# A decoder step on one core: the small work of the projection jobs dealt out behind three of their quarters instead of one

**Trace summary.** The page is one execution under the profiler, slowest core; times in us unless marked ns, Lnnn a source line. Parts: engine busy times, 40 slices in busy tenths (PEclk is TensorE's granted clock), DMA queues, the critical chain, the costliest instruction groups (busy, mean ns, idle before and its releaser), DMA issues.

```text
span 605.6 us, 12108 instructions
## 1 busy us (share of the span) xinstructions
PE 574.4 (95%) x4470; PEld 469.6 (78%) x4470; DVE 400.9 (66%) x926; ACT 277.7 (46%) x604; POOL 151.6 (25%) x196
## 2 busy tenths in 40 slices
PE   4999999988999999999999999999999999999995
PEld 1488785765775987786776768998999999998784
DVE  0454126969879546887866764888676787857963
ACT  6242236043221435766657653455735454533443
POOL 1226450360350437553653440000000000000130
PEclk9899999999899989999999999999999999999998
DMA  8991731331442355001301305531424315085012
GB/s 313 384 350 24 267 138 59 119 79 52 149 121 85 103 159 159 2 1 32 110 2 40 102 1 140 145 104 32 146 65 139 71 57 153 1 296 166 0 37 112
DMA packets 52426, 68.39 MB, mean 113 GB/s; under 512 B 5089, under 2 KB 34969, under 8 KB 52208
## 3 DMA queue, kind: packets, MB, share of 16 engines
q1 hardware_dynamic: 49744, 56.85, 30.9%
q10 hardware_dynamic: 1808, 6.34, 3.0%
q0 software_dynamic: 816, 4.43, 1.8%
HBM read 63.02 MB, written 6.66 MB: 115 GB/s over the span
## 4 chain that ended last, share of the span: by engine, by line
PE 69%; DVE 15%; ACT 5%; issue 4%; SPq 3%; DMA 2%; POOL 1%; DVEq 0%; ACTq 0%; POOLq 0%
PE psum L1030 8%; PE psum L1248 8%; PE psum L1032 7%; PE psum L1031 7%; PE psum L1309 6%; PE psum L1571 5%; PE psum L1539 5%; PE psum L1494 5%; PE psum L1409 3%; PE psum L1056 2%; PE psum L1164 2%; DVE tab L2447 2%; SPq L826 2%; DVE w_lo L2123 2%; DVE w_lo L2127 1%
## 5 line engine op out<-in xcount | busy, mean ns | idle before, releaser
L940 POOL TENSOR_TENSOR w_lo<-stage,w_hi 128x1024 fp32r<-128x1024 f32 (+2 forms) x22 | 44.2, 2010 | 107.7 <-ACT w_hi L1717 107.7
L1717 ACT ACTIVATE w_hi<-stage 128x1024 fp32r<-128x1024 f32 (+2 forms) x38 | 37.0, 974 | 73.4 <-PE psum L1032 38.4
L1030 PE MATMUL psum<-w_hi,hT_hi 128*128 128x512 f32 (+3 forms) x192 | 69.7, 363 | 0.3 <-issue 0.3
L1031 PE MATMUL psum<-w_hi,hT_lo 128*128 128x512 f32 (+3 forms) x192 | 67.5, 351 | 0.0
L1032 PE MATMUL psum<-w_lo,hT_hi 128*128 128x512 f32 (+3 forms) x192 | 67.4, 351 | 0.0
L1021 POOL TENSOR_TENSOR y<-y,final_g 128x512 f32<-128x512 f32 (+1 forms) x5 | 7.8, 1584 | 211.4 <-ACT merged L2010 211.4
L1890 ACT ACTIVATE prob<-psum,softmax_stats 128x384 f32<-128x384 f32 (+2 forms) x96 | 49.4, 528 | 7.8 <-DVE softmax_stats L2324 7.7
L1001 POOL TENSOR_SCALAR prob<-prob,softmax_stats,gates 128x384 f32<-128x384 f32 (+2 forms) x64 | 38.8, 621 | 24.2 <-DVE softmax_stats L2371 24.1
L1030 PEld LDWEIGHTS psum<-w_hi,hT_hi 128*128 128x128 f32 x192 | 37.4, 195 | 9.4 <-issue 3.3
L2324 DVE CUSTOM_DVE_ANT_0 psum<-psum,tab 128x128 f32<-128x128 f32 (+5 forms) x78 | 34.5, 490 | 12.6 <-PE psum L1494 8.5
L1032 PEld LDWEIGHTS psum<-w_lo,hT_hi 128*128 128x128 f32 x192 | 37.3, 194 | 4.4
(11 more groups left out here) (386 smaller groups left out, 1526.7 us busy)
## 6 DMA issues: line engine op xcount, KB each, us to landing
stage<-in_w_in SPq DMA_DIRECT2D x10, 1024.0 KB, 5.7
stage<-in_w_ada SPq DMA_DIRECT2D x8, 1024.0 KB, 10.0
stage<-in_w_in SPq DMA_DIRECT2D x10, 512.0 KB, 5.9
tab<-in_w_in SPq DMA_DIRECT2D x4, 1024.0 KB, 5.6
staging<-in_x_prompt ACTq DMA_DIRECT2D x4, 512.0 KB, 5.5
cached<-in_cache_nsa_kv SPq DMA_DIRECT2D x32, 64.0 KB, 2.3
stage<-in_cache_nsa_kv SPq DMA_DIRECT2D x16, 128.0 KB, 2.2
stage<-in_state_nsa_win_kv SPq DMA_DIRECT2D x2, 1024.0 KB, 6.6
```

What stands on the lines that cost most here:

```text
L940: last = pool.tensor_tensor(dst, src, hi.bitcast(F32), ALU.subtract)
L1030: mm(out, left[0], right[0], start=first, stop=False, skip_group_check=True)
L1031: mm(out, left[1], right[0], start=False, stop=False, skip_group_check=True)
L1717: last = A(dst, src, ACT.Copy)
```

**Starting point.**

- Time, median of 3 runs (range): 606.21 us (606.16 to 606.89)
- Profiled execution: its own time, its span: 608.25 us, 605.6 us
- TensorE busy: 574.4 us (95% of the span)
- VectorE, ScalarE, GpSimd busy: 400.9, 277.7, 151.6 us
- TensorE busy in 60 to 100, 100 to 140, 140 to 180, 180 to 220 us: 38.67, 36.63, 38.38, 37.90 us of 40 each
- Granted TensorE clock in the same four stretches: 1.00, 1.00, 0.96, 0.96
- Longest waits of TensorE in 60 to 235 us: for `w_lo` of GpSimd; for `rT` of ScalarE; for issue: 2.0; 1.4; 1.2 us
- `split_hi` of 128x1024 on ScalarE in the timeline: 1.06 us

**Computes.**

```python
h, gate_ada = ada_norm(x, c, norm_g, w_ada, b_ada)       # silu(c) @ w_ada + b_ada gives shift, scale, gate
f, nsa_rows, win_rows, dsa_rows, idx_rows = in_projection(h, w_in, pos)   # h @ w_in, columns split, rope
ctx = nsa_context(nsa_rows, cmp_pe, cmp_w1, cmp_w2)      # silu(blocks @ w1) @ w2 for compressed keys and values
# DSA indexer: relu(idx_q . idx_k) weighted by idx_w, summed over heads, then the topk of each row
score = jnp.einsum('bths,bth->bts', jax.nn.relu(dots), idx_w) * (IDX_HEADS ** -0.5)
_, sel = lax.top_k(jnp.where(causal[None], score, NEG), topk)
# then compressed, selected and window attention, gated attention over sel, two up projections, merge, w_out
```

**Modification.** The small work of a job is divided into three parts, which TensorE does behind quarters 0, 1 and 2. ScalarE does in each third first the split, then its share of that third's small work. VectorE does selection rounds ahead of most thirds' small work (and behind two of them), in other numbers per job than before but with the same sum. In `LOADS` the compression weights (`cmpw`) go behind the job's second weight load, and the modulation weights (`ada`) take their place, so the slots of jobs 3 and 4 have other tenants; the second gather of cached rows goes ahead of `("ada", 5, 0)`.

```diff
 def _plan_aux():
...
-    for kind, n, e in (("mod", (4, 0), "a"), ("qi", 0, "a"), ("modT", (4, 0), "v"), ("qi", 1, "v"), ("ki", 0, "a"),
-                       ("si", 0, "v")):
-        add(1, kind, n, e)
...
+    add(1, 0, ("mod", (4, 0), "a"))
+    add(1, 1, ("qi", 0, "a"), ("qi", 1, "v"), ("ki", 0, "a"), ("si", 0, "v"))
+    add(1, 2, ("modT", (4, 0), "v"), *dots(1))
+    add(2, 0, ("ikT", 0, "a"), ("ikT", 1, "v"), ("sdots", 0, "a"))
+    add(2, 1, ("ssum", 0, "v"), ("cmpT", 0, "v"), ("cmpT", 1, "a"), ("k", SLC, "a"), ("kn", SLC, "v"), *dots(2))
+    add(2, 2, *dots(3))
+    add(3, 0, ("mod", (4, 1), "a"), *queries(PLAIN, range(4)), ("qs", PLAIN, "v"))
+    raw, q = raws(0), queries(ROT, range(4))
+    add(3, 1, ("modT", (4, 1), "v"), q[0], raw[1], raw[0], q[1], raw[2], raw[3])
+    add(3, 2, q[2], q[3], ("qs", ROT, "v"), ("hid", 0, "a"))
+    raw, q = raws(1), queries(DSAQ, range(4))
+    add(4, 0, ("mod", (5, 0), "a"), ("ck", 0, "v"), q[0], q[1])
+    add(4, 1, ("modT", (5, 0), "v"), q[2], raw[1], raw[0], q[3], raw[2], raw[3])
+    add(4, 2, ("qs", DSAQ, "v"), ("hid", 1, "a"))
+    add(5, 0, ("selx", 0, "a"), ("selx", 1, "a"), ("cvp", 0, "v"), ("cvs", 0, "a"))
+    add(5, 1, ("mod", (5, 1), "a"), ("grow", 0, "v"), ("grow", 1, "v"))
+    add(5, 2, ("modT", (5, 1), "v"), ("k", WIN, "a"), ("kn", WIN, "v"))
...
-    for job, extra in ((1, [("ada", 4, 0)]), (2, []),
-                       (3, [("cmpw", 0, 0), ("ada", 4, 1)]),
-                       (4, [("cmpw", 1, 0), ("ada", 5, 0)]), (5, [("ada", 5, 1)])):
-        LOADS.extend([("w", job, 0), *extra, ("w", job, 1)])
+    for job, first, second in ((1, [("ada", 4, 0)], []), (2, [], []),
+                               (3, [("ada", 4, 1)], [("cmpw", 0, 0)]),
+                               (4, [("ada", 5, 0)], [("cmpw", 1, 0)]), (5, [("ada", 5, 1)], [])):
+        LOADS.extend([("w", job, 0), *first, ("w", job, 1), *second])
...
-CACHED_BEFORE = [("w", 1, 1), ("w", 3, 0), ("cmpw", 1, 0)]
+CACHED_BEFORE = [("w", 1, 1), ("w", 3, 0), ("ada", 5, 0)]
...
-                    if q == 0 and job < G0:
-                        aux(job)
+                    if q < 3 and job < G0:
+                        aux(job, q)
...
             for job in range(G0):
-                aux(job)
-                for n in before_evac(job):
+                for third, n in enumerate(before_evac(job)):
                     split_hi(n)
+                    aux(job, third)
                 read_tiles(job)
...
+            AHEAD = {(2, 0): (1, 4), (2, 1): (1, 5), (2, 2): (1, 5), (3, 0): (1, 2), (3, 1): (2, 4), (3, 2): (2, 4),
+                     (4, 0): (2, 1), (4, 1): (3, 2), (4, 2): (3, 1), (5, 0): (3, 2), (5, 1): (3, 3), (5, 2): (3, 2)}
+            BEHIND = {(3, 2): (2, 7), (4, 2): (3, 2)}
             for job in range(G0):
-                aux(job)
-                if job == 2:
-                    rounds(1, 16)
-                elif job == 3:
-                    select_samples()
-                    rounds(2, 4)
-                elif job > 3:
-                    rounds(3, 4)
+                for third in range(3):
+                    if (job, third) in AHEAD:
+                        rounds(*AHEAD[job, third])
+                    aux(job, third)
+                    if (job, third) == (4, 2):
+                        select_samples()
+                    if (job, third) in BEHIND:
+                        rounds(*BEHIND[job, third])
                 read_tiles(job)
```

More of the change, by code:

```diff
@@ L101, in _plan_aux @@
     aux = []
[L103 to L108, removed]
-    for kind, n, e in (("mod", (4, 0), "a"), ("qi", 0, "a"), ("modT", (4, 0), "v"), ("qi", 1, "v"), ("ki", 0, "a"),
-                       ("si", 0, "v")):
-        add(1, kind, n, e)
-    for kind, n, e in (("cmpT", 0, "v"), ("cmpT", 1, "a"), ("k", SLC, "a"), ("kn", SLC, "v"), ("ikT", 0, "a"),
-                       ("ikT", 1, "v")):
-        add(2, kind, n, e)
@@ L116, in _plan_aux @@
[L116 to L139, removed]
+    def add(job, part, *works):
+        aux.extend(((job, part), kind, n, e) for kind, n, e in works)
@@ new lines, in queries, with raws, dots @@
+    def queries(which, pairs):
+        return [("q", (which, j), "av"[j % 2]) for j in pairs]
+    def raws(which):
+        return [("raw", (which, n), "av"[n % 2]) for n in range(4)]
+    def dots(*tiles):
+        return [("dots", (t, h), "a") for t in tiles for h in range(4)]
+    add(1, 0, ("mod", (4, 0), "a"))
+    add(1, 1, ("qi", 0, "a"), ("qi", 1, "v"), ("ki", 0, "a"), ("si", 0, "v"))
+    add(1, 2, ("modT", (4, 0), "v"), *dots(1))
+    add(2, 0, ("ikT", 0, "a"), ("ikT", 1, "v"), ("sdots", 0, "a"))
@@ L591, in aux_last_read @@
         def aux_last_read(job):
-            return sum(x[0] <= job + 1 for x in AUX)
+            return sum(x[0][0] <= job + 1 for x in AUX)
         def job_pieces(job):
@@ L1323, in turn_tiles, with aux @@
                 return last
-            def aux(slot):
+            def aux(*slot):
                 for i, (at, kind, n, _) in enumerate(AUX):
@@ L2217, in aux @@
                         continue
-                    if kind == "ck":
-                        rounds(2, 8)
-                    elif kind == "cvp":
-                        rounds(2, 4)
-                        rounds(3, 4)
                     dve.wait_ge(aux_done, i + 1)
@@ L2250, in rounds @@
             def rounds(t, count):
+                own()
                 for _ in range(count):
```

**Effect.** Change in run time: +2.8%.

| | before | after |
|---|---|---|
| Time, median (range) | 606.28 us (606.16 to 606.89) | 623.8 us (623.48 to 625.15) |
| Ratio, 95% interval | | 1.0284 (1.0255 to 1.0313) |
| Profiled execution: its time, its span | 608.25 us, 605.6 us | 623.53 us, 621.6 us |
| First matmul of job 1 to first of the stage behind job 5 | 54.28 to 229.06: 174.78 us | 54.14 to 245.56: 191.42 us |

What follows compares the result with a forecast made beforehand. TensorE was taken to bound the projection jobs. 18 us lost to new waits, 3 to 5 us won back, so about 13 us more: 619 us, 8 times in 10 between 610 and 626; slower 0.85.

Steps and rivals of the forecast that it cites:

- The mechanism of the forecast: Jobs 3, 4, 5: ScalarE's quarter 2 split awaits the second weight load, TensorE stands three items later; 18 us in all.
- the three waits: TensorE's waits in jobs 3, 4 and 5 behind ScalarE's split of quarter 2: some 6.5, 6 and 5.5 us.
- a gain of 3 to 5 us: Projection jobs: the amount won back, set against 18 us lost.
- 4 to 6 us: Projection jobs: won back from TensorE's waits between small items and perhaps a little of the 0.96 clock.
- The 1.5 us for ten more changes between large and small matmuls: TensorE in the projection jobs: a cost of about 1.5 us, taken off the 4 to 6 us won back.
- a wait for job 3's first weight: Job 2's last third: dots wait behind that weight's split, eating up the gain from removing the 2.0 us `w_lo` wait.
- a little of the clock: Projection jobs: perhaps a little of the 0.96 clock won back, within the 4 to 6 us.
- The way to the other side: Second loads leave several microseconds sooner as GpSimd splits quarter 1 earlier; no new wait, about 601 us; faster 0.12.

**Why the prediction was right, and which of its terms were off.**

**The main cause, shown.** The kernel is slower because ScalarE does each third's weight split before it empties TensorE's banks, and the split stands for a weight load that has not landed. With ScalarE's small work put back ahead of the split, and nothing else, the kernel took 610.13 us (1.0048 of the kernel before) instead of 623.8 us (1.0284). By these ratios the order on ScalarE is worth 14.3 of 17.2 us. With it put back only in the first thirds of jobs 3, 4 and 5 the kernel took 610.7 us (1.0033). In the trace the split of job 3's quarter 2 waited 9.62 us for its load and started at 143.63 us; the copy of the modulation sum, which TensorE had finished at about 140.05 us, began behind it at 144.72 us, and TensorE stood 4.29 us with all three banks full.

The Trainium skill's page "TensorE: Matmul & The Clock Gate", section "Architectural detail: the array is 16× 32×32, not 1× 128×128", states that ScalarE's queue is strictly first in, first out. The trace agrees: the sum was ready 4.7 us before its copy began, and nothing passed the waiting split.

**The mechanism of the forecast held.** It said that the second weight loads of jobs 3, 4 and 5 would leave only when GpSimd had split quarter 1, that ScalarE would wait for them, and that TensorE would stand three items later. That is what happened, in those three places. That the sum came near (13 us slower forecast, 17.5 us measured) owes something to luck, since its terms were off in both directions: the three waits were put 6.9 us too high and a gain of 3 to 5 us was taken off that did not come, while job 2 (4.4 us of waiting) and the clock (2.0 us) were not counted as losses. The sum itself was loose too: 4 to 6 us less 1.5 us is 2.5 to 4.5 us, not 3 to 5, and 18 less 3 to 5 is 13 to 15 us. The 1.5 us for ten more changes between large and small matmuls stands on no row, and no run shows it by itself.

**The size of these waits was put too high: 18 us, measured 11.1 (4.3, 2.1 and 4.7).** The forecast let the loads leave 2.0, 1.2 and 0.8 us after the small work of their job had begun; they left 0.6 us before, 0.1 us after and 0.7 us after. In job 3 the small work began 7.4 us later than in the kernel before (138.99 against 131.59 us), and the load left only 4.8 us later than the one that had waited for the same event (138.44 against 133.62 us). The split could start 5.2, 3.75 and 4.35 us after the load's issue, not 5.7 to 5.9 (in jobs 4 and 5 from 186.06 to 189.81 and from 223.16 to 227.51 us). In job 4 TensorE's three items were also longer than priced, 3.1 us instead of 2.2.

**Job 2 was priced at nothing and cost 4.4 us of waiting.** The forecast set a wait for job 3's first weight against the old wait of 2.0 us for its low part. The old wait did go, but the new one was 4.4 us, with a slow clock behind it (0.67 of full from 122.6 to 132 us). The weight was no later than before; what is new is that TensorE's banks are emptied behind its split. Putting the old order back in that third alone gave 3.6 us (ratio 1.0224, 1.0193 to 1.0254); the wait in job 3 then grew from 4.3 to 6.4 us, since TensorE came sooner to the next late load.

**The gain of 3 to 5 us was not there.** Apart from the four new waits (15.4 us in all), TensorE idled 8.5 us in the stretch, against 9.3 us before: the old 2.0 us wait for GpSimd's low part went, one of 2.3 us at the start of job 5 came, and the rest moved. With the order put back and one late modulation load avoided, the kernel with its small work in three parts took 606.02 us, a ratio of 0.9995 (0.9968 to 1.0022). So dividing the small work neither gives nor costs anything that these runs can measure, within about 0.3%. The rival, that the three parts or the new order of loads are what costs, is left with the 0.5% that remained with the order put back. That was job 4's modulation, which the three parts put first in the job's small work: its load, behind a 20.17 us gather in the queue, had not landed, and TensorE stood 4.4 us. Moving the modulation back by a third took the time from 1.0048 to 0.9995.

**The clock was counted on the wrong side.** The forecast hoped to win back a little of the clock, which was at 0.96 in part of the stretch. Three of the new waits had a slow clock behind them, and over the stretch it fell from 0.98 to 0.96. Two windows of the kernel after, ahead of the 4.69 us wait in job 5 and behind it:

```profile
219.50:222.40 2.90, 2.90 (x25) 2.84 (x24) 2.43 (x12) 0.00 (x0) 2.01 (x5) 1.00 0.00 0
...
230.00:234.00 4.00, 4.00 (x20) 4.00 (x20) 0.04 (x1) 0.23 (x1) 0.00 (x0) 0.50 0.00 0
```

TensorE was busy throughout both, at a granted clock of 1.00 and of 0.50. From the first of the 24 matmuls of quarter 1 to the next instruction it took 5.3 us (229.69 to 234.95); the same for quarter 0 of that job, with as many matmuls, was 3.0 us (219.44 to 222.48). So that wait cost 4.7 us and then 2.2 us more. The net loss over the stretch is no more than 2.0 us, because the kernel before had slow stretches of its own which the kernel after has not (0.72 of full in 155 to 160 us, 0.66 in 215 to 220 us).

**The way to the other side did not come about.** It was that the second loads leave several microseconds sooner. Giving them a slot of their own did take their three waits away, but 622.66 us remained: other loads then landed late. ScalarE's splits in the last thirds of jobs 3 and 4 stood 8.85 and 8.67 us for the first weight of the next job; behind the first of them TensorE waited 2.5 us, behind the second it did not. Further new waits were 2.9 us ahead of a compression matmul and 1.8 us for modulation weights, and the one in job 2 stayed.

**What to carry to other kernels.**

On an engine that works in order, put what empties another engine's banks ahead of work that may wait for a load. In the kernel before ScalarE stood 9.59 us for job 3's first weight, and TensorE lost only 2.0 us there; with the banks emptied behind that split it lost 4.4 us. Before such a reorder, list for each load what must be used up before it can leave, and compare that with the first instruction that now waits for it. Taking one wait away in a chain with two staging slots brings the next late load to the front, so price the waits together: here the removal of a 4.4 us wait gave 3.6 us in one kernel, and that of three waits of 11.1 us in all gave 2.1 us in another, which is not clear of the noise.

**What the runs showed of the hardware.**

The cost of a stall of TensorE was larger than its length in job 5: matmuls of 256 columns started 0.12 us apart ahead of the 4.69 us wait and 0.21 us apart behind it, at a granted clock of 1.00 and of 0.50, which are 2.4 and 1.2 GHz. The Trainium skill's page "TensorE: Matmul & The Clock Gate", section "Part 1: The HAM clock gate (the "warmup" mystery)", gives these as the two states of the clock; the two spacings here agree.

Not every stall had this price, and a slow clock came without one too. Behind the 2.07 us wait in job 4 the granted clock stayed at 1.00 (191 to 196 us). In the kernel before, job 5's small work ran from 212.25 to 217.24 us with no wait of 0.4 us in it, and yet the granted clock was 0.66 in this window:

```profile
215.00:220.00 5.00, 5.00 (x29) 4.54 (x29) 3.37 (x12) 1.23 (x2) 1.28 (x1) 0.66 1.05 339
```

Over the whole stretch of jobs 1 to 5 the same matmuls (1,043 or 1,044 records) were busy for 160.15 us at a mean granted clock of 1.00, 165.44 us at 0.98 and 167.48 us at 0.96, in the kernel with small work first and job 4's modulation a third later, in the kernel before and in the kernel after. TensorE idled 10.7, 9.3 and 23.9 us in them, so idle time alone does not order the clock. Each is a single profile, and whether the three parts are what keeps the clock at 1.00 in the first was not tried.
